# Experts of a two-layer encoder: sends in twos after each half, and gathers that leave out empty slots

**Profile.** How to read it: one execution, slowest core, us unless ns; L and a number is a source line. 1 busy time by engine, 2 the same in 40 slices (tenths; PEclk the granted TensorE clock), 3 DMA queues, 4 the chain that set the end, 5 groups by cost and what they waited for, 6 DMA issues and landing times. The chain is left out here.

```text
span 1729.4 us, 19687 instructions
## 1 busy us (share of the span) xinstructions
PE 1542.0 (89%) x7604; PEld 847.3 (49%) x7604; DVE 772.8 (45%) x1506; ACT 415.7 (24%) x794; POOL 44.6 (3%) x48
## 2 busy tenths in 40 slices
PE   2979999659999999999868899995699999999994
PEld 2758887633333333333256798885333333333331
DVE  3374547224344444344435735643144443444444
ACT  3524444201111111111225244522011111111112
POOL 1000000000000000000000000000000000000000
PEclk9989999759999999999879899996799999999998
DMA  6211111499999999999341122107999999999992
GB/s 219 92 37 52 59 50 49 171 385 421 420 420 421 421 420 421 420 421 420 162 160 50 38 74 84 51 1 290 383 420 421 421 421 420 421 420 421 420 421 105
DMA packets 89958, 472.33 MB, mean 273 GB/s; under 512 B 12288, under 2 KB 25088, under 8 KB 40576
## 3 DMA queue, kind: packets, MB, share of 16 engines
q1 hardware_dynamic: 85248, 454.19, 64.8%
q0 software_dynamic: 4608, 16.78, 2.4%
HBM read 464.65 MB, written 6.29 MB: 272 GB/s over the span
## 5 line engine op out<-in xcount | busy, mean ns | idle before, releaser
L1376 PE MATMUL pz<-e_raw,xs 128*64 128x512 f32 x2048 | 494.1, 605 | 7.6 <-DMA e_raw<-in_expert_w_up 4.8
L1528 DVE TENSOR_TENSOR x<-x,side 128x512 f32<-128x512 f32 x256 | 175.6, 688 | 218.1 <-PE side L1410 217.2
L1391 PE MATMUL pz<-e_raw,hs 128*64 128x512 f32 x1024 | 250.2, 612 | 6.2 <-DVE hs L1515 6.2
L1376 PEld LDWEIGHTS pz<-e_raw,xs 128*64 128x64 f32 x2048 | 131.7, 137 | 247.6 <-issue 239.9
L837 DVE TENSOR_TENSOR w_lo<-raw,w_hi 128x384 fp32r<-128x384 f32 (+1 forms) x160 | 95.4, 609 | 176.4 <-ACT w_hi L667 176.0
L1478 ACT ACTIVATE act_g<-pz 64x512 f32<-64x512 f32 x64 | 37.8, 590 | 564.2 <-PE pz L1376 564.2
L443 PE MATMUL pz<-w_hi,a_hi 128*128 128x384 f32 (+1 forms) x448 | 167.1, 373 | 3.7 <-ACT arena L714 1.7
L1544 DVE SCALAR_TENSOR_TENSOR y_lo<-pz,weight_of,y_hi 64x512 fp32r<-64x512 f32 x128 | 96.0, 750 | 162.7 <-ACT y_hi L1486 160.6
L443 PE MATMUL pz<-w_hi,a_lo 128*128 128x384 f32 (+1 forms) x448 | 161.3, 360 | 0.0
L443 PE MATMUL pz<-w_lo,a_hi 128*128 128x384 f32 (+1 forms) x448 | 161.3, 360 | 0.0
L1486 ACT ACTIVATE y_hi<-pz,weight_of 64x512 fp32r<-64x512 f32 x128 | 87.4, 682 | 295.3 <-PE pz L1391 293.6
(11 more groups left out here) (225 smaller groups left out, 1394.5 us busy)
## 6 DMA issues: line engine op xcount, KB each, us to landing
e_raw<-in_expert_w_gate SPq DMA_DIRECT2D x128, 1024.0 KB, 25.4
e_raw<-in_expert_w_up SPq DMA_DIRECT2D x128, 1024.0 KB, 26.2
e_raw<-in_expert_w_down SPq DMA_DIRECT2D x128, 1024.0 KB, 27.0
raw<-in_w_in SPq DMA_DIRECT2D x12, 1536.0 KB, 6.7
raw<-in_w_in SPq DMA_DIRECT2D x4, 2048.0 KB, 12.6
raw<-in_w_out SPq DMA_DIRECT2D x4, 2048.0 KB, 7.8
h_rows<-h SPq DMA_DIRECT2D x8, 512.0 KB, 12.6
x<-in_x SPq DMA_DIRECT2D x1, 2048.0 KB, 7.8
```

What stands on the lines that cost most here:

```text
L1376: last = pe.matmul(gu[e_par][CAP * w:CAP * w + CAP, :], xs[:, kt, CAP * e_par:CAP * e_par + CAP], source[w][:, 512 * k:512 * k + 512], sta ...
L1391: last = pe.matmul(yp[CAP * c:CAP * c + CAP, :], hs[:, f, :], source[:, D * k + 512 * c:D * k + 512 * c + 512], start=(f == 0), stop=(f == ...
L1528: dve.tensor_tensor(to, to, sums[i % 2][:], ALU.add).then_inc(sem["combined"], 1)
```

**Timings so far.**

- median of the runs: 1732.54 us
- the profiled execution's own time: 1731.22 us
- span in its profile, first to last instruction: 1729.4 us
- TensorE busy: 1542.0 us, 89%
- VectorE, ScalarE, GpSimd busy: 772.8, 415.7, 44.6 us
- mean DMA rate over the span: 273 GB/s
- granted TensorE clock, mean: 0.944 of full speed

**Computes.**

```
grp   = argmax(h @ w_group)                      # one group of 4
top 2 of the 8 experts of that group, gates = softmax(top) * p_grp
each of the 32 experts, over the tokens that chose it:
    ys = (silu(xs @ w_gate[e]) * (xs @ w_up[e])) @ w_down[e]
x = x + sum over a token's two experts of gate * ys
```

**Modification.** The change has two parts.

The sends of a pair go in twos, each two behind a whole half instead of between its groups: 0 and 1 after the first gate and up half, 2 and 3 after the second, 4 and 5 after the first down half, 6 and 7 after the second. VectorE's additions are put in the matching order. As sends 6 and 7 now read `y_hi` after the second down half, ScalarE's `high` of the next expert with the same partitions waits for the pair's last send.

The gather leaves out empty slots. Token numbers are kept plus one in `at`, so that an empty slot reads 0; VectorE subtracts one, and adds 4096 times "below zero" to give `idx`. The transfer is given a bound of 511, and rows beyond it are not read. `xg` is cleared by GpSimd at the start of the block, so that skipped rows hold numbers.

```diff
+NO_ROW = 4096
...
-    put("token", i[:, None] + P * np.arange(TT)[None, :])
+    put("token", 1 + i[:, None] + P * np.arange(TT)[None, :])
...
                 pool.indirect_dma_start(xg[:], None, T["h_dram"],
-                                        bass.IndirectOffsetOnAxis(ap=idx[:, pair:pair + 1], axis=0)
-                                        ).then_inc(sem["gathered"], 16)
-
+                                        bass.IndirectOffsetOnAxis(ap=idx[:, pair:pair + 1], axis=0),
+                                        bounds_check=S - 1, oob_is_err=False).then_inc(sem["gathered"], 16)
+
+            pool.memset(xg[:], 0.0).then_inc(sem["rows_cleared"], 1)
+            pool.wait_ge(sem["rows_cleared"], 1)
             pool.wait_ge(sem["idx_ready"], 1)
             gather(0)
...
             def body(b, q=None, done=None):
-                adds = [(done, i) for i in range(8)] if done is not None else []
-                skip = [(None, None)] * 2
+                def send(*pieces):
+                    for i in pieces if done is not None else ():
+                        send_back(done, i)
+
                 if b % 2:
                     pe.wait_ge(sem["xs_ready"], q)
-                gate_up_half(b + 1, 0, skip + adds[0:2])
+                gate_up_half(b + 1, 0)
+                send(0, 1)
                 turn_hidden(b)
-                gate_up_half(b + 1, 1, adds[2:6])
+                gate_up_half(b + 1, 1)
+                send(2, 3)
...
-                down_half(b, 0, adds[6:8])
+                down_half(b, 0)
+                send(4, 5)
                 down_half(b, 1)
+                send(6, 7)
...
             def high(b):
                 unit_done(act, b, "down", 1)
+                if b % 2 == 0 and b >= 2:
+
+                    act.wait_ge(sem["summed"], 8 * ((b - 2) // 2) + 8)
...
                 hidden_turned(b)
                 if done is not None:
-                    for i in range(2, 6):
-                        add(done, i)
+                    add(done, 2)
+                    add(done, 3)
                 if q is not None:
                     tokens(q)
                 hidden(b + 1)
                 if done is not None:
-                    add(done, 6)
-                    add(done, 7)
+                    for i in range(4, 8):
+                        add(done, i)
                 low(b)
...
-            dve.tensor_copy(idx[0:CAP, :], pairs[0:CAP, 0, :])
-            dve.tensor_copy(idx[CAP:P, :], pairs[CAP:P, 1, :]).then_inc(sem["idx_ready"], 1)
-            dve.tensor_copy(token_of[0:CAP, :], pairs[0:CAP, 0, :])
-            dve.tensor_copy(token_of[CAP:P, :], pairs[CAP:P, 1, :])
+            dve.tensor_scalar(token_of[0:CAP, :], pairs[0:CAP, 0, :], -1.0, None, ALU.add)
+            link(dve.tensor_scalar(token_of[CAP:P, :], pairs[CAP:P, 1, :], -1.0, None, ALU.add))
+            link(dve.tensor_scalar(empty[:], token_of[:], 0.0, float(NO_ROW), ALU.is_lt, ALU.mult))
+            dve.tensor_tensor(idx[:], token_of[:], empty[:], ALU.add).then_inc(sem["idx_ready"], 1)
```

**After the run.** Faster: a run takes 0.8% less time than it did.

The changed kernel takes 1716.1 us (median; 1713.7 to 1721.5) against 1730.5 (1728.0 to 1732.7): a ratio of 0.992, 95% interval 0.9902 to 0.9939. The profiled execution took 1714.9 us with a span of 1713.0, 16.4 less than before. The forecast was 1715, with 17.2 us saved; the medians differ by 14.4.

The account below looks back on a forecast made before the run. TensorE and DMA (420 GB/s) were taken as balanced limits of the expert stage. A layer saves 6.8 + 1.4 + 0.4 = 8.6 us, two 17.2: 1731.2 - 17.2 = 1714.0, with 1.3 to the median 1715; range 1708 to 1731.

Parts of the forecast that it names:

- What bounds: Expert stage: TensorE and DMA both full; TensorE alone could end 2.5 us a layer earlier, DMA not at all.
- The beat of 28.0 early and 30.5 late: Sign in the expert stage: gathers' beat drops from 29.41 to about 28.0 us early, about 30.6 in the last third.
- Sends in twos: TensorE's send-back bodies: 1.4 us a body, 21 us a layer, nearly all spent waiting for DMA; 1.4 us stays.
- The price of a second send: TensorE: in a second send right behind a first, matmuls follow at 0.23 us instead of 0.33.
- The last body: Body 30, behind the last bound wait for weights: keeps its 1.4 us gain from sends in twos.
- Rows left out: Gathers 2 to 15 of a layer: busiest engine saves 3 rows of 8 at 0.162 us each, 6.8 us a layer.
- rival of fixed partitions: Gather: each engine serves fixed partitions, so the busiest saves only 5.2 and 4.5 us a layer; total 1720 us; chance 0.22.
- The start: Path to the first gather: +0.4 us for VectorE instructions, -0.8 for a faster landing; net -0.4 us a layer.
- The clock: Slower rival: TensorE's waits in the last five pairs lower its clock, ten falls a layer cost 31 us; 1751; chance 0.07.
- a clock under 1.00 inside the stage: Sign that the forecast is wrong: TensorE's granted clock below 1.00 within the expert stage.
- full halving with the shortest start: Rival: gather rows halve evenly, 9.1 us a layer, 1711 us; with the shortest start 1708; full halving's chance 0.19.

**Why the prediction came out, step by step.**

- **What bounds.** Shown by the parts alone: 1.0, 3.2 and together 14.4 us. The beat of 28.0 early and 30.5 late was forecast as 28.0 and 30.6.
- **Sends in twos.** The price of a second send was right:

```profile
567.51 0.50 PE L1408 MATMUL side<-y_hi,back 128*128 128x512 f32 x1
567.85 0.40 PE L1408 MATMUL side<-y_lo,back 128*128 128x512 f32 x1
568.08 0.39 PE L1408 MATMUL side<-y_hi,back 128*128 128x512 f32 x1
568.31 0.40 PE L1408 MATMUL side<-y_lo,back 128*128 128x512 f32 x1
568.64 1.94 PE L1393 MATMUL pz<-e_raw,hs 128*64 128x512 f32 x8
```

 0.34, 0.23, 0.23 and 0.33 between them, as read from the tail; the pair's beat fell by 1.39 us. The last body kept 1.5 of it, forecast 1.4, and the moved sends made no new wait in the steady stretch.
- **Rows left out.** Left-out rows shorten the transfers, the place decides and the slowest engine counts: that mechanism is shown. The term was 0.8 us a layer too small: 7.6, which at 0.154 us a row is 3.5 of 8 rows, where I took 3. That the two are close is luck. The 3 was chosen between 0 and 4; by the grouping the busiest engine saves only 2.3 and 2.0 rows of 8, and what makes up for the rest, that engines are up to 3.5 us apart without any rows, was not in the sum. The rival of fixed partitions has its mechanism shown and its price refuted: 5.2 and 4.5 us were forecast by it, as if all engines stood equally without their rows.
- **The start.** This step failed: -0.4 was forecast; the wait for the gather grew by 1.0 and 0.4 us. The two VectorE instructions cost the 0.4 put down for them. The register move ahead of the gather was not in the list of what the step issues: 0.65. And the gather with half its rows is hardly quicker to land: against the run with all rows read, waits of 10.8 and 10.4 became 10.5 and 9.7, that is 0.3 and 0.7, where 0.8 was taken.
- **The clock.** One of the prediction's own signs of being wrong, a clock under 1.00 inside the stage, did appear. The rival's falls came, three over both layers in the profiled run and not ten in each, and 1.6 us each, not 3.1. At 761.65 above, a wait of 2.28 us is followed by 5.26 us instead of 3.65, in a window with a granted clock of 0.66 (between its two levels, 1.2 and 2.4 GHz, in part at each); the next wait is 0.66 instead of some 2.3. The transfers went on meanwhile, so the loss is taken out of the next wait. It costs time only where no wait for weights follows.

The steps' errors cancelled: 0.8 too little a layer in the transfers, 0.8 too much on average in the start, and an end that scatter made 0.6 us longer on average. That 1715 lies within 1.1 us of the median is luck in one more respect: the median before was 1732.5 us when it was forecast and 1730.5 over all runs. One bound was added up wrong: full halving with the shortest start makes 1707 by the prediction's own terms, not 1708.

**What to carry to other kernels.**

Where two limits lie close together, measure each part of a change alone: here 1 and 3 us, and 14 together. Where some rows of a transfer are left out, ask which engines they belong to: equal bytes gave 1711 or 1728 us by their place alone. A layout that spreads the empty slots can be tried, though here it shortened the transfers by 0.9 us in one layer and by 0.1 or less in the other. And count what a new argument of an instruction puts into the queue ahead of it: a constant bound cost 0.65 us on the path until it was written beforehand.

**What the runs showed of the hardware.**

A row that the bound leaves out of an indirect gather still sends a packet: with no row read the software queue has the same 4608 packets with 0.02 MB instead of 16.78. One takes 9.8 ns on its engine, against 166.8 ns for a row that is read, so 112 of them are about 1.1 us of an engine's time (an estimate from these two).

With equal loads the 16 engines of a transfer are up to 3.5 us apart after 424 us of full transfers (no row read). An engine that alone has more to do costs its own work less the lead that it had: 13.4 of 17.3 us for the first one.

The granted clock after a wait: over the changed kernel and the eleven experiments that have waits for weights, none of 77 such waits under 2.0 us is followed by slower records, but 43 of 80 longer ones are (16 records in 5.0 us or more instead of 3.65), and waits of the same 2.85 us go both ways.
